# The last sum of an encoder layer made by TensorE in PSUM, and a third gate room for the expert weights

**Profiler page.** The page is one execution under the profiler, slowest core; times in us unless marked ns, Lnnn a source line. Parts: engine busy times, 40 slices in busy tenths (PEclk is TensorE's granted clock), DMA queues, the critical chain, the costliest instruction groups (busy, mean ns, idle before and its releaser), DMA issues.

```text
span 1055.3 us, 14944 instructions
## 1 busy us (share of the span) xinstructions
PE 941.5 (89%) x5054; PEld 590.4 (56%) x5055; DVE 435.5 (41%) x1034; ACT 271.2 (26%) x525; POOL 127.7 (12%) x112
## 2 busy tenths in 40 slices
PE   6979999989999989985999999999999999999930
PEld 6768887557788966874444444444444443443310
DVE  3963223666457343365323223333333223232336
ACT  4433113775441334012111111111111111111111
POOL 0600000300033002150002000000000000000005
PEclk9989999999999999976999999999999999999975
DMA  9553223021222222452299769999999999999843
GB/s 351 214 125 137 81 80 135 16 76 36 81 81 80 80 80 47 160 211 108 89 388 420 276 234 382 424 424 426 421 424 426 425 422 424 425 424 423 359 149 132
DMA packets 50122, 255.83 MB, mean 242 GB/s; under 512 B 7776, under 2 KB 9824, under 8 KB 29600
## 3 DMA queue, kind: packets, MB, share of 16 engines
q1 hardware_dynamic: 44256, 248.60, 58.9%
q0 software_dynamic: 2752, 4.20, 1.1%
q10 hardware_dynamic: 3072, 2.46, 0.9%
HBM read 248.89 MB, written 11.34 MB: 247 GB/s over the span
## 4 chain that ended last, share of the span: by engine, by line
PE 66%; DMA 16%; DVE 7%; issue 3%; ACT 3%; POOL 3%; SPq 0%; ACTq 0%; POOLq 0%; DVEq 0%
PE PS L1713 18%; DMA units<-in_w_up 15%; PE PS L1351 7%; PE PS L1353 7%; PE PS L1352 7%; PE PS L1723 7%; PE PS L1651 5%; PE PS L1458 2%; PE PS L1474 2%; DVE w_lo L917 2%; PE PS L1664 1%; PE PS L1573 1%; DVE H L904 1%; PE PS L1619 1%; PE PS L1341 1%
## 5 line engine op out<-in xcount | busy, mean ns | idle before, releaser
L1713 PE MATMUL PS<-units,Q 128*64 128x512 f32 x544 | 239.0, 593 | 12.2 <-issue 8.3
L1715 PE MATMUL PS<-units,Q 128*64 128x512 f32 x560 | 246.4, 594 | 0.0
L1713 PEld LDWEIGHTS PS<-units,Q 128*64 128x64 f32 x544 | 73.2, 137 | 162.4 <-issue 162.4
L1723 PE MATMUL PS<-units,Q 128*64 128x512 f32 x280 | 126.5, 596 | 13.3 <-issue 12.4
L1725 PE MATMUL PS<-units,Q 128*64 128x512 f32 x280 | 127.0, 598 | 0.0
L536 POOL DMA_INDIRECT y_dram<-R,sidx x32 | 34.3, 1072 | 505.2 <-DVE sidx L1262 277.1
L1272 DVE TENSOR_TENSOR Q<-lnB,PS 64x512 f32<-64x512 f32 x35 | 24.1, 690 | 167.4 <-ACT lnB L818 167.3
L818 ACT ACTIVATE lnB<-PS 64x512 f32<-64x512 f32 x35 | 20.6, 590 | 231.6 <-PE PS L1715 231.6
L1723 PEld LDWEIGHTS PS<-units,Q 128*64 128x64 f32 x280 | 35.7, 136 | 76.2 <-issue 74.3
L1715 PEld LDWEIGHTS PS<-units,Q 128*64 128x64 f32 x560 | 75.5, 137 | 0.0
L1351 PE MATMUL PS<-aT_hi,w_hi 128*128 128x512 f32 (+1 forms) x200 | 71.5, 357 | 0.0
(11 more groups left out here) (217 smaller groups left out, 1619.1 us busy)
## 6 DMA issues: line engine op xcount, KB each, us to landing
units<-in_w_up SPq DMA_DIRECT2D x32, 2048.0 KB, 19.7
units<-in_w_down SPq DMA_DIRECT2D x32, 2048.0 KB, 17.7
units<-in_w_gate SPq DMA_DIRECT2D x31, 2048.0 KB, 15.1
units<-in_w_in SPq DMA_DIRECT2D x4, 2048.0 KB, 9.0
units<-in_xkv SPq DMA_DIRECT2D x3, 2048.0 KB, 13.9
units<-in_w_out SPq DMA_DIRECT2D x2, 2048.0 KB, 7.6
units<-in_xq SPq DMA_DIRECT2D x2, 2048.0 KB, 8.3
units<-in_xo SPq DMA_DIRECT2D x2, 2048.0 KB, 8.4
```

What stands on the lines that cost most here:

```text
L1713: nc.tensor.matmul(PS[0:HALF, s, :], xgT(u)[:, k, slots], gate[:, k, :], start=(k == 0), stop=(k == KC - 1))
L1715: last = nc.tensor.matmul(PS[HALF:P, s, :], xgT(u)[:, k, slots], up_w(u)[:, k, :], start=(k == 0), stop=(k == KC - 1))
L1723: nc.tensor.matmul(PS[0:HALF, 5 + s, :], hidT(u)[:, k, slots], down_w(u)[:, k, 0:512], start=(k == 0), stop=(k == FC - 1))
```

**Starting point.**

| what | before |
|---|---|
| time, median of 3 runs | 1057.52 us (1057.43 to 1058.15) |
| time of the profiled execution | 1057.01 us |
| span of the profiled execution | 1055.3 us |
| busy TensorE / VectorE / ScalarE / GpSimd | 89% / 41% / 26% / 12% |
| DMA share 540 to 580 us | 1.01 |
| DMA share 595 to 605, 605 to 615, 615 to 625 us | 0.38, 0.96, 0.66 |
| DMA share 625 to 635, 635 to 645, 645 to 655 us | 0.27, 1.01, 0.92 |
| DMA share 700 to 950 us (every 50 us) | 1.01 to 1.02 |
| last matmul ends (time in the span) | 1012.4 us |
| granted TensorE clock 950 to 1000, 1000 to 1056 us | 1.00, 0.65 |
| read-back of `y_dram`: first issue, 8 transfers | 1016.74 us, median 9.9 us to landing |

**Task.**

```python
h = layer_norm(ALPHA * h + xa, ln2_g[l], ln2_b[l])          # end of the cross-attention part
ff = hierarchical_moe(h, ...)                               # top-1 group, top-2 of its 8 experts
h = layer_norm(ALPHA * h + ff, ln3_g[l], ln3_b[l])          # the sum that the change is about

# hierarchical_moe: 512 tokens of 1024 floats, 32 experts, every token goes to two of them
for g in range(4):
    for e in range(8):
        hid = jax.nn.silu(xt @ w_gate[g, e]) * (xt @ w_up[g, e])      # 1024 x 512 each
        y = y + (gate[:, g, e:e + 1] * hid) @ w_down[g, e]            # 512 x 1024
```

**Patch.** The gate room of `u` = 0 alternates between the first room and `gate_w2`, the residual's former room, in every odd pair; its load no longer waits for `gu_done` of the pair before, and the loop's body on TensorE and SyncE holds two pairs. `H` is not written back. VectorE makes eight diagonal matrices (`scaled`) of the routing weights. After the loop TensorE adds, in PSUM, `h2_hi + h2_lo` (times an identity) and the two scaled `comb` tiles for each of four token tiles; VectorE normalises from PSUM into `H`. ScalarE does nothing there, GpSimd only the power for the reciprocal root. The last gain and bias are loaded ahead: the gain before the expert loop's loads, the bias once the last `hid` is made.

```diff
+        same = parts("same", 6 * UNIT + 4096 + 9216 + 8192 + 2048 + 2432, P)
+        scaled = lambda r, t: (XW[:, 1280 + P * (4 * r + t):1408 + P * (4 * r + t)] if 4 * r + t < 5 else
+                               XW[:, 2560 + P * (4 * r + t - 5):2688 + P * (4 * r + t - 5)])
...
+            sp.dma_start(lnG[:, :], ln3_g.partition_broadcast(P)).then_inc(gain3_in, 16)
-            def load_pair(pair, expert):
+            def load_pair(pair, expert, odd):
                 for u in range(2):
-                    for s in range(2):
-                        sp.wait_ge(gu_done[s], pair * 2 + (u - 1))
-                    if not (isinstance(pair, int) and (pair, u) == (1, 0)):
-                        sp.dma_start(runs(gate_w(u)), ...).then_inc(gate_in[u], 16)
+                    second = odd and u == 0
+                    gate, landed = (gate_w2, gate_w2_in) if second else (gate_w(u), gate_in[u])
+                    if u:
+                        for s in range(2):
+                            sp.wait_ge(gu_done[s], pair * 2)
+                    if not (second and isinstance(pair, int)):
+                        sp.dma_start(runs(gate), ...).then_inc(landed, 16)
+                    if u == 0:
+                        for s in range(2):
+                            sp.wait_ge(gu_done[s], pair * 2 - 1)
                     sp.dma_start(runs(up_w(u)), ...).then_inc(up_in[u], 16)
                     for s in range(2):
                         sp.wait_ge(down_done[s], pair * 2 + (u - 1))
                     sp.dma_start(unit(3 * u + 2), ...).then_inc(down_in[u], 16)
...
+            for s in range(2):
+                sp.wait_ge(hid_ok[s], pairs * 2)
+            sp.dma_start(lnB[:, :], ln3_b.partition_broadcast(P)).then_inc(lng_in[3], 16)
             for u in range(2):
                 sp.wait_ge(row_out[u], pairs * 16)
...
-                if t == 0:
-                    sp.dma_start(lnG[:, :], ln3_g.partition_broadcast(P)).then_inc(lng_in[3], 16)
-                    sp.dma_start(lnB[:, :], ln3_b.partition_broadcast(P)).then_inc(lng_in[3], 16)
...
 VectorE, after the second pair:
-            for t in range(NT):
-                last = tt(H[:, t, :], h2_hi[:, t, :].bitcast(F32), h2_lo[:, t, :].bitcast(F32), ALU.add)
+            nc.vector.tensor_copy(same[:, :], ident[:, :])
+            for r in range(2):
+                for t in range(NT):
+                    last = ts(scaled(r, t), ident[:, :], gatew[:, t, r:r + 1], None, ALU.mult)
...
 VectorE, after the loop (the two scaled adds per tile left out of the old form):
+                mixed = PS[:, 2 * t:2 * t + 2, :]
+                dve.wait_ge(mixed_ok, t + 1)
+                for c in range(2):
+                    last = nc.vector.bn_stats(stats[:, t, c, :], mixed[:, c, :])
+                link(last)
+                nc.vector.bn_aggr(meanvar[:, t, :], ...).then_inc(var_ok, 1)
+                dve.wait_ge(var_ok, n + 1)
+                link(stt(H[:, t, :], mixed.rearrange("p c f -> p (c f)"), meanvar[:, t, 0:1], lnG[:, :], ALU.subtract, ALU.mult))
+                dve.wait_ge(lng_in[3], 16)
+                dve.wait_ge(rstd_ok, n + 1)
+                stt(H[:, t, :], H[:, t, :], rstd[:, t:t + 1], lnB[:, :], ALU.mult, ALU.add).then_inc(h_ok, 1)
...
 TensorE:
-            visits(0)
-            visits(1)
-            with pe.Fori(2, pairs) as p:
-                visits(p)
+            visits(0, False)
+            visits(1, True)
+            with pe.Fori(2, pairs, 2) as p:
+                visits(p, False)
+                visits(p + 1, True)
+
+            pe.wait_ge(factors_ok, 1)
+            for s in range(2):
+                pe.wait_ge(ya_ok[s], pairs * 2)
+                pe.wait_ge(yd_ok[s], pairs * 2)
+            for t in range(NT):
+                for b in range(2):
+                    for part in range(2):
+                        nc.tensor.matmul(PS[:, 2 * t + b, :], same[:, :], h2_half(part, b)[:, t, :],
+                                         start=(part == 0), stop=False)
+            for t in range(NT):
+                for r in range(2):
+                    pe.wait_ge(comb_in[r][t], 16)
+                    for b in range(2):
+                        last = nc.tensor.matmul(PS[:, 2 * t + b, :], scaled(r, t), comb[:, t, r, 512 * b:512 * b + 512],
+                                                start=False, stop=(r == 1))
+                last.then_inc(mixed_ok, 1)
```

More of the change, by code:

```diff
@@ L289, in build @@
         down_in = [sem(f"down_in{u}") for u in range(2)]
-        hi2_ok, lo2_ok, h_back = map(sem, ["hi2_ok", "lo2_ok", "h_back"])
+        hi2_ok, lo2_ok = map(sem, ["hi2_ok", "lo2_ok"])
         logits_done, gexp_in, gexp_ok, chosen_ok, pos_done, table_ok = map(
@@ L300, in build @@
                          "xt2_done", "xgt_ok"))
-        dve_loop, comb_ok, comb_used, pool_turn, gatew_ok, weighed_ok = map(
-            sem, ["dve_loop", "comb_ok", "comb_used", "pool_turn", "gatew_ok", "weighed_ok"])
-        gain_ok, scaled_ok, shift_ok = map(sem, ["gain_ok", "scaled_ok", "shift_ok"])
+        dve_loop, pool_turn, factors_ok, mixed_ok, gain3_in = map(
+            sem, ["dve_loop", "pool_turn", "factors_ok", "mixed_ok", "gain3_in"])
         comb_in = [[sem(f"comb_in{r}_{t}") for t in range(NT)] for r in range(2)]
@@ L423, in _ @@
             sp.dma_start(runs(gate_w2), gate_src[2]).then_inc(gate_w2_in, 16)
-            def load_pair(pair, expert):
+            sp.dma_start(lnG[:, :], ln3_g.partition_broadcast(P)).then_inc(gain3_in, 16)
+            def load_pair(pair, expert, odd):
                 for u in range(2):
-                    for s in range(2):
-                        sp.wait_ge(gu_done[s], pair * 2 + (u - 1))
-                    if not (isinstance(pair, int) and (pair, u) == (1, 0)):
-                        sp.dma_start(runs(gate_w(u)), gate_src[bass.ds(expert + u, 1)].rearrange("a p b n -> p (a b) n")).then_inc(gate_in[u], 16)
+                    second = odd and u == 0
[4 more added lines that the diff above has]
+                    if not (second and isinstance(pair, int)):
+                        sp.dma_start(runs(gate), gate_src[bass.ds(expert + u, 1)].rearrange("a p b n -> p (a b) n")).then_inc(landed, 16)
+                    if u == 0:
+                        for s in range(2):
+                            sp.wait_ge(gu_done[s], pair * 2 - 1)
                     sp.dma_start(runs(up_w(u)), up_src[bass.ds(expert + u, 1)].rearrange("a p b n -> p (a b) n")).then_inc(up_in[u], 16)
@@ L435, in load_pair @@
                     sp.dma_start(unit(3 * u + 2), down_src[bass.ds(expert + u, 1)].rearrange("a p n -> p (a n)")).then_inc(down_in[u], 16)
-            load_pair(1, 2)
-            with sp.Fori(2, NE // 2) as p:
-                load_pair(p, p * 2)
+            load_pair(1, 2, True)
+            with sp.Fori(1, NE // 4) as q:
+                load_pair(q * 2, q * 4, False)
+                load_pair(q * 2 + 1, q * 4 + 2, True)
             sp.wait_ge(table_ok, 2)
@@ L443, in _ @@
                 with sp.Fori(NE // 2, pairs, NE // 2) as base:
-                    with sp.Fori(0, NE // 2) as p:
-                        load_pair(base + p, p * 2)
+                    with sp.Fori(0, NE // 4) as q:
+                        load_pair(base + q * 2, q * 4, False)
+                        load_pair(base + q * 2 + 1, q * 4 + 2, True)
+            for s in range(2):
+                sp.wait_ge(hid_ok[s], pairs * 2)
+            sp.dma_start(lnB[:, :], ln3_b.partition_broadcast(P)).then_inc(lng_in[3], 16)
             for u in range(2):
@@ L451, in _ @@
                     sp.dma_start(comb[:, t, r], y_src[t, :, r]).then_inc(comb_in[r][t], 16)
-                if t == 0:
-                    sp.dma_start(lnG[:, :], ln3_g.partition_broadcast(P)).then_inc(lng_in[3], 16)
-                    sp.dma_start(lnB[:, :], ln3_b.partition_broadcast(P)).then_inc(lng_in[3], 16)
             for t in range(NT):
[L456 to L459, removed]
+                sp.wait_ge(h_ok, 3 * NT + t + 1)
                 sp.dma_start(out[0, P * t:P * t + P, :], H[:, t, :]).then_inc(out_done, 16)
@@ L557, in _ @@
             pool.sem_inc(pool_turn, 1)
[L559 to L578, removed]
+            for t in range(NT):
+                layer_rstd(3 * NT + t)
         @block.scalar
@@ L853, in _ @@
                 visits(p)
[L855 to L863, removed]
         @block.vector
@@ L1242, in _ @@
             link(stt(gatew[:, :, 0], small[:, 8, :], 1.0 / ALPHA, small[:, 6, :], ALU.mult, ALU.mult))
-            tt(gatew[:, :, 1], gatew[:, :, 0], small[:, 4, :], ALU.mult).then_inc(gatew_ok, 1)
+            link(tt(gatew[:, :, 1], gatew[:, :, 0], small[:, 4, :], ALU.mult))
             dve.wait_ge(table_ok, 2)
@@ L1297, in _ @@
             visits(1)
-            for s in range(2):
-                dve.wait_ge(gu_done[s], 3)
-            for t in range(NT):
```

(26 more changed lines are left out.)

**Effect.** The edit saved 0.98% of the run time.

The changed kernel takes 1046.22 us as a median of five runs (1045.91 to 1050.84), the kernel before 1057.52 us (five runs, 1056.96 to 1058.42): a ratio of 0.9902, 95% interval 0.9888 to 0.9916, or 11.3 us less. The profiled execution took 1046.14 us, its span is 1044.4 us, 10.9 us under the span before.

What follows compares the result with a forecast made beforehand. Transfers set the loop's pace, and the end behind the last matmul was to shorten: 1057.5 - 8 - 0.5, written as 1050 us, or 1047 with a short root; 1049 us was taken, range 1043.5 to 1054.5.

Steps and rivals of the forecast that it cites:

- TensorE's first tile: End behind the last matmul: four logical f32 matmuls for a tile, each two instructions of 0.45 us, about 3.5 us.
- VectorE's four tiles: End: from statistics to last operation VectorE needs 5.0 us a tile, in sequence, so it ends at 1044 us, 8 us earlier.
- 1057.5 - 8 - 0.5: Time before, less 8 us at the end and 0.5 us in the loop's stream; written as 1050 us.
- The third gate room: Loop's weight stream: fills one gap with the next gate load, but following loads wait for the same counts; 0 to 1 us.
- TensorE's residual part: End: the residual's sixteen TensorE instructions fall into the wait for the read-back.
- if the root takes its short time: End: VectorE's tiles then take 4.3 us instead of 5.0, and the kernel's time is 1047 us.
- its way to a slower kernel: Clock low during the whole sum: 7 us a TensorE tile, 1.5 us lost in the loop, 1060 us; chance of slower 0.07.
- the bias's landing and the additions on GpSimd and ScalarE: End of the kernel before: these held up the 32 us for four tiles, from first read-back to VectorE's last operation.

**Why the prediction was right, and which term was off.**

The forecast was 1049 us in a range of 1043.5 to 1054.5, and 1046.22 us came, the side and the range with it. Two terms of its sum were off and partly cancelled: TensorE's first tile took 1.9 us more than it gave, VectorE's four tiles 3.6 us less. Its sum, 1057.5 - 8 - 0.5, comes to 1049, the value that it forecast, and not to the 1050 that it wrote. Point by point:

- **The third gate room gives 0 to 1 us**, because the loads behind the one that it brings forward wait for the same counts. Right in the mechanism, and the size isn't contradicted. The DMA share of 625 to 635 us rose from 0.27 to 0.79, that of 635 to 645 us fell from 1.01 to 0.55, and from 655 to 950 us the stream was full in both (1.01 to 1.02). With the room undone alone the kernel took 1047.72 us (1047.07 to 1048.36) instead of 1046.22 (1045.91 to 1050.84). The loop from 649 us to its last matmul took 362.3 to 364.1 us in four kernels with the room and 362.7 to 363.3 us in three without, so its worth can't be told from the spread.
- **TensorE's residual part falls into the wait for the read-back.** Right: sixteen instructions from 1012.0 to 1015.9 us, the first read-back landing at 1019.5 us.
- **TensorE's first tile takes 3.5 us.** Missed by 1.9 us: it took 5.4 us, since the granted clock fell to 0.5 just as the tile began and was back at 1.0 some 3.5 us later. The prediction had the low clock only as its way to a slower kernel; it came, but for half of the first tile and no longer.
- **VectorE takes 5.0 us a tile, or 4.3 if the root takes its short time.** This is the term that was mis-sized: it took 4.1 us in all four tiles, 3.6 us less over the four than at 5.0. The 5.0 us were read from the last tile of the kernel before, in which VectorE waits 0.83 us for GpSimd's part of the root. That wait did not belong to the norm but to where VectorE reads: its first norm operation read two tensors in SBUF, and GpSimd's operation beside it, 0.23 us in the changed kernel, took 1.31 us, as these lines of the kernel before show:

```profile
1048.87 1.28 DVE L901 SCALAR_TENSOR_TENSOR H<-H,meanvar,lnG 128x1024 f32<-128x1024 f32 x1
1048.92 1.31 POOL L493 TENSOR_SCALAR rstd<-meanvar 128x1 f32<-128x1 f32 x1 [3.93 <-DVE meanvar L894]
```

When VectorE read the sum from PSUM, GpSimd's operation took 0.22 to 0.23 us in every tile and VectorE did not wait. With the sum still made by TensorE but copied to SBUF first, GpSimd's operation was at 1.31 to 1.32 us again, VectorE waited 0.86 to 0.88 us a tile, and VectorE ended 32.8 us behind the last matmul instead of 30.2, although TensorE's first tile took 1.7 us less there; that kernel took 1051.17 us.
- **What had held up the end before.** The prediction named the bias's landing and the additions on GpSimd and ScalarE (ScalarE only scales there). These were on the path, but taking them off it alone gives little: with the gain and the bias loaded ahead in the kernel before it took 1056.65 us, and with the sum on VectorE alone, loads and rooms as changed, 1056.11 us (ratio 0.9991, interval 0.9977 to 1.0005). The sum parted over three engines had been about as good as the sum on VectorE alone.

The main cause of the 11.3 us is that TensorE now makes each tile's sum, in PSUM, so that VectorE has only the norm left on its path and reads it from PSUM. With the sum put on VectorE instead, loads and rooms as changed, the kernel took 1056.11 us against 1046.22, and no gain was left that the timed runs show. VectorE's part of a tile is 7.6 us in that kernel and 4.1 us with the change: 2.6 us are the two scaled additions, 0.9 us is the wait for GpSimd that reading from PSUM removes. Over four tiles these are 14 us; TensorE's first tile, which nothing hides, takes 5.5 us of them back (1019.46 to 1024.95), and what stays is some 8.1 us: VectorE ended 38.3 us behind the last matmul with the sum on VectorE alone and 30.2 us with the change. The other 1.6 us of the end's 9.7 lie between the three engines of before and VectorE alone with the loads out of its way, and the timed runs don't show them. Of the 11.3 us, that leaves 1.6 us outside the end, whose cause is open: the last matmul came 1.2 us sooner, but neither the third room nor the spread between executions is shown to be why.

Read directly against the kernel before, VectorE's four tiles took 15.3 us less (31.7 down to 16.4). Six scaled additions of 1.3 us went (GpSimd made the other two), 7.6 us of waiting went (1.4 us for the bias, 2.2 us for GpSimd's addition, 4.0 us for the root), and two operations that had taken 2.4 us longer beside GpSimd's additions took their usual 1.28 us; against that VectorE took over two operations of 1.3 us. The longer of the two stood in the third tile of the kernel before:

```profile
1042.65 2.34 POOL L568 TENSOR_TENSOR H<-H,lnB 128x1024 f32<-128x1024 f32 x1
1042.79 3.28 DVE L904 SCALAR_TENSOR_TENSOR H<-H,rstd,lnB 128x1024 f32<-128x1024 f32 x1 [3.19 <-POOL rstd L494]
```

The Trainium skill, page "SBUF — State Buffer", section "Who interferes with whom", has a rule that bears on GpSimd's wait: a VectorE instruction with two SBUF inputs contends with a GpSimd instruction that reads SBUF. By the Trainium skill, same page, section "Summary: rules for kernel authors", the second of the two to issue blocks until the first has finished. The traces agree, both ways round. With the sum on VectorE alone, GpSimd's operation, started 0.06 us behind VectorE's on two SBUF tensors, took 1.32 us and ended 0.1 us behind it; beside the same operation with one input in PSUM it took 0.23 us. In the third tile of the kernel before GpSimd was first: VectorE's operation, started 0.14 us behind GpSimd's addition of 2.34 us, took 3.28 us and ended 1.1 us behind it.

**What to carry to other kernels.**

Where a chain on VectorE ends a kernel and TensorE has nothing left to do, diagonal matrices let TensorE make the weighted sum in PSUM; what counts is VectorE's time for a tile, here 7.6 us down to 4.1, against one tile of TensorE that nothing hides. Before a small GpSimd operation is put beside a VectorE operation on the path, look at where VectorE reads: beside one with two SBUF inputs the small one took 1.3 us here, beside one with an input in PSUM 0.23 us. Before a weight stream gets one more room, look at whether the loads behind the one that it brings forward can start sooner as well; here they couldn't, and the gap that was filled opened again 10 us later, as the DMA share shows.

**What the runs showed of the hardware that had not been expected.**

The granted clock went both ways over almost the same wait. With TensorE idle for 3.5 us between the residual's part and the first read-back it was at 0.5 as the first tile began in the changed kernel, and with the third room undone it fell to 0.5 in the first tile behind a wait of 3.4 us. Behind 3.2 us in the kernel with the gain and the bias loaded where they were, and behind 3.5 us in the one that copies the sum to SBUF, it stayed at 1.0, and the first tile took 3.7 us instead of 5.4. What decided it between these executions was not tried; it moved the first tile by 1.7 us.

VectorE's operations took the same time from either memory: the statistics of a tile 1.29 us from PSUM and from SBUF, the first norm operation 1.28 us from PSUM and 1.28 to 1.29 us from SBUF.
